# The convolution branch's second half in three passes instead of native fp32, in a chunk-causal encoder layer on eight cores

## The chip, the cores and the metric

The kernel runs on the 8 cores of one Trainium2 chip, the same program on each, with no exchange between cores. The time of a run is that of the slowest core on the device, in microseconds (us). Before the change it was 761.48 us, the median of 3 runs (761.17 to 761.58).

Engines are named as the profile names them: PE is the matrix engine (PEld its weight loads), DVE the vector engine, ACT the scalar engine, POOL the GpSimd engine, SP the engine that issues most of the DMAs.

## The reference, cut to what matters

One layer on 1024 rows of 1024 columns, in fp32. Each core takes 128 rows of its own.

```
x = x + 0.5 * swiglu(rms_norm(x) ...)                      # first feed-forward
h = rms_norm(x); proj = h @ w_in                           # all branches and gates
y_conv = silu(layer_norm(depthwise_conv(a * sigmoid(g)))) @ conv_w_pw     # 512 -> 1024
y_att  = chunked_attention(q, k, v) @ att_w_o
y_mem  = memory_attention(mq, ...) @ mem_w_o
y = gate0 * y_conv + gate1 * y_att + gate2 * y_mem         # sigmoid gates
x = x + y @ w_out
x = x + 0.5 * swiglu(rms_norm(x) ...)                      # second feed-forward
out = rms_norm(x)
```

The change lies between the branches' projections (`@ conv_w_pw`, `@ att_w_o`, `@ mem_w_o`), the gated sum `y`, and `y @ w_out`.

## The kernel before, in words

**Units.** The weights come as a stream of 512 KB units of 128 x 1024 values, which SP loads in the order in which PE uses them. Behind the first feed-forward they are numbered from 0. Units 56 to 67 (`U_MIX`) belong to the six half branches, two units each: conv, mem and att for columns 0 to 511 of `y`, then mem, att and conv for columns 512 to 1023. Units 68 to 75 (`U_OUT`) are `w_out`, and from 76 (`U_FFN2`) the second feed-forward follows. The conv branch's second half is units 66 and 67.

**Two ways to multiply.** A unit that is cut goes in three passes (`step`, L668 to L672): ACT rounds it to a high part (`split_hi`, L1165, `w_hi`), DVE subtracts that from the unit for a low part (`cut_lo`, L505, `w_lo`), and PE multiplies high by high, high by low and low by high. A unit in `PLAIN` (L224) is not cut: PE multiplies it in native fp32 straight from where it was loaded, which the trace shows as two records a matmul. Before the change, 66 and 67 (`last_branch`, L1035) and 68, 69, 70 and 75 of `w_out` are plain.

**Four slots.** `w_hi` and `w_lo` have `CUT` = 4 slots each, and unit u takes slot u mod 4. So ACT may write a unit's high part only when PE has used the last cut unit before it in the same slot (`cut_before`, L232, and the wait on `w_used`, L1161). For unit 71 that is unit 63 before the change, since 67 is plain.

**What sets the order.** The order on each engine is written out by hand, and each engine works through its list strictly as written, so that an instruction that waits holds all behind it. Around the change:

- PE: `branch(0)` to `branch(4)`, then the last branch with `turn_y(0)` in its middle (four transposes of the first half of `y`, which wait for `mix(2)`), then `w_out` by `OUT_ORDER` (L1077). I call its steps n = 0 to 7, on units 68 to 75. n = 0 waits for ACT's copy `yt` of the turned rows, n = 2 comes behind `turn_y(1)`, which waits for `mix(5)`, and n = 3 waits for `yt_lo` and for the low part of unit 71.
- DVE: `mix(i)` (L1980) multiplies branch i by its gate and adds it to `y`; `mix(0)` and `mix(3)` are one instruction, the others two. Low parts stand between them (`split_lo`).
- ACT: high parts and the gates' sigmoids, then `yt` and `yt_hi`, the copies of the turned `y` (L1503, L1506).

**Loads.** Each load of SP waits until the slot that it fills is free: for a cut unit its low part is awaited, for a plain unit its use by PE (L618 to L635). Sixteen units are on their way or in use at a time.

Of the kernel before, what the change touches and what calls it, by code (L numbers as in the profile page):

```python
# [74 lines left out]
U_CONV = U_MV + 4  # L75
U_Q = U_CONV + 2 * CT
# [4 lines left out]
U_MIX = U_GATE + 24  # L81
# [4 lines left out]
CUT = 4  # L86
# [121 lines left out]
def raw_slot(u):  # L208

    if u < U_WIDE:  # L210
        return u % RAW, u - RAW if u >= RAW else None
    i = (u - U_WIDE) % (2 * RAW)
    return (RAW + i if i < RAW else (U_WIDE + i) % RAW), u - 2 * RAW if u >= U_WIDE + RAW else None


def raw_count(u):

    return ((F_UNITS // F_RAW if raw_slot(u)[0] < F_RAW else 0)
            + sum(raw_slot(v)[0] == raw_slot(u)[0] for v in range(u + 1)))
# [1 line left out]

PLAIN = {*range(U_CONV, U_Q), U_OUT - 2, U_OUT - 1, U_OUT, U_OUT + 1, U_OUT + 2, U_OUT + 7}  # L224


def is_cut(u):
# [24 lines left out]
def program(nc, a, y_out):  # L252
    bias_rows = nc.dram_tensor("bias_rows", (HEADS, P, LOC), F32, kind="Internal").ap()
    with ExitStack() as ctx:
# [159 lines left out]
        def bank(b):  # L414
            return ps[:, b * BANK:(b + 1) * BANK]
# [77 lines left out]
        def raw(u):  # L493

            i = raw_slot(u)[0]
            return in_two(w_raw[:, i, :]) if i < RAW else w_wide[:, 2 * (i - RAW):2 * (i - RAW) + 2, 0:PIECE]
# [170 lines left out]
        def _(pe):  # L667
# [346 lines left out]
            def turn_y(c):  # L1014
                pe.wait_ge(y_done, 3 * c + 3)
                for i in range(4):
                    k = 4 * c + i
                    mm = nc.tensor.transpose(bank(6 + c)[:, i * P:(i + 1) * P], y[:, k * P:(k + 1) * P], ident[:])
                mm.then_inc(y_turned, 1)

            def branch(i):

                operand = {CONV_BRANCH: (ct_hi, ct_lo), MEM_BRANCH: (om_hi, om_lo), ATT_BRANCH: (o_hi, o_lo)}[MIX[i][0]]
                if i < 3:

                    pe.wait_ge(logits_done, 4 + i)
                for j in range(2):
                    u = U_MIX + 2 * i + j
                    lo_wait(pe, u)
                    for k in range(2):  # L1030
                        mm = step(bank(MIX_BANK[i]), both(*operand, ALL, 2 * j + k), weight(u, k * BANK, BANK),
                                  j == 0 and k == 0, j == 1 and k == 1)
                    mm.then_inc(w_used, 1)

            def last_branch():  # L1035

                for j in range(2):
                    if j == 1:
                        turn_y(0)
                    u = U_OUT - 2 + j  # L1040
                    pe.wait_ge(w_loaded[raw_slot(u)[0]], 16 * raw_count(u))
                    for k in range(2):
                        mm = nc.tensor.matmul(bank(MIX_BANK[5]), ct[:, 2 * j + k, :], raw(u)[:, k, :],  # L1043
                                              start=j == 0 and k == 0, stop=j == 1 and k == 1)
                    mm.then_inc(w_used, 1)

            for n in range(ITEMS + 1):
# [17 lines left out]
            branch(2)  # L1065
            branch(3)
            branch(4)
            last_branch()

            def turn_res(c):  # L1070
                pe.wait_ge(h2_done, c + 1)
# [80 lines left out]
        def _(act):  # L1152
            cut_to = [0]

            def split_hi(n):

                for u in filter(is_cut, range(cut_to[0], min(n, UNITS))):
                    act.wait_ge(w_loaded[raw_slot(u)[0]], 16 * raw_count(u))
                    if u >= CUT:

                        act.wait_ge(w_used, cut_before(u) + 1)  # L1161
                    else:

                        act.wait_ge(f_used, min(len(ALL_PIECES) - F_CUT + 2 * (u + 1), len(ALL_PIECES)))
                    nc.scalar.activation(in_two(w_hi[:, u % CUT, :]), raw(u), ACT.Copy).then_inc(w_hi_done, 1)  # L1165
                cut_to[0] = max(cut_to[0], n)
# [331 lines left out]
                nc.scalar.activation(gates[:, gate_cols(i)], gates[:, gate_cols(i)], ACT.Sigmoid).then_inc(sig_done, 1)  # L1498


            split_hi(U_OUT + 4)
            act.wait_ge(y_turned, 1)
            copy(yt[:].rearrange("p k c -> p (k c)"), bank(6), yt_done)  # L1503
            split_hi(U_FFN2 - 1)
# [73 lines left out]
        def _(dve):  # L1578
            cut_to = [0]

            def split_lo(n):

                for u in range(cut_to[0], min(n, UNITS)):
                    if is_cut(u) and lo_on_vector(u):
                        cut_lo(dve, nc.vector, u, w_lo_dve)
                cut_to[0] = max(cut_to[0], n)
# [393 lines left out]
            def mix(i):  # L1980
                s = slice(MIX[i][1] * BANK, (MIX[i][1] + 1) * BANK)
                sig, src = gates[:, gate_cols(i)], bank(MIX_BANK[i])
                dve.wait_ge(w_used, U_MIX + 2 * i + 2)
                dve.wait_ge(sig_done, i + 1)
                if i % 3 == 0:
                    nc.vector.tensor_tensor(y[:, s], sig, src, ALU.mult).then_inc(y_done, 1)
                else:

                    dve.wait_ge(y_done, i)
                    nc.vector.tensor_tensor(y_part[:], sig, src, ALU.mult).then_inc(y_part_done, 1)  # L1990
                    dve.wait_ge(y_part_done, i - i // 3)
                    nc.vector.tensor_tensor(y[:, s], y[:, s], y_part[:], ALU.add).then_inc(y_done, 1)
# [2 lines left out]
            cut_out(probs_of(ITEMS - 1)[0])  # L1995
            split_lo(U_MIX + 2 + CUT)
            mix(0)
            split_lo(U_MIX + 6 + CUT)
            for i in range(1, 4):
                mix(i)  # L2000
            split_lo(U_OUT + 4)
            mix(4)
            split_lo(U_OUT + 5)
# [191 lines left out]
```

## Time and profile before

| What | Value |
|---|---|
| Median of 3 runs | 761.48 us (761.17 to 761.58) |
| Profiled execution, its own time | 762.09 us |
| Its span (first to last instruction, slowest core, core 0) | 760.3 us; the eight cores 757.9 to 760.3 us |
| PE busy | 748.5 us, 98% of the span, 4414 matmul records |
| DVE, ACT, POOL busy | 637.1, 403.2 and 306.2 us |
| Conv branch's second half on PE (L1043) | 8 records, the first at 640.4 us |
| Weight units loaded | 153 into `w_raw`, 54 into `w_wide`, 512 KB each |

The span is what the trace covers; the run's own time has 1.8 us more around it. Of a matmul the profile models the end, so that PE's rate is read from the starts of its records and not from their lengths. A row of the timeline merges instructions of one line that follow each other without a gap (x4); its second number is the length of the whole row. In brackets stands the engine's idle time ahead of the row and what ended it.

### The profile page before, as it was taken

Reading aid. Unit: us, or ns where it says so; the run is one execution under the profiler, and the core shown is the slowest. Engines: PE = TensorE matmul, PEld = TensorE weight load, DVE = VectorE, ACT = ScalarE, POOL = GpSimd, SP = SyncE. Lnnn points to the kernel's source line nnn. Section 1 sums busy time; section 2 is a strip of 40 time slices with the busy share of each in tenths; the row PEclk is TensorE's granted clock in tenths of the full one; section 3 lists DMA queues with packets and bytes.
Section 4 is the critical chain, followed back from the end, with each engine's and each line's share of the span. In section 5 each row is a group of like instructions: output and inputs, shape, how many; then the busy total and the mean of one; then the engine's idle time right before and its main releaser. Section 6 shows DMA issues by size and latency. Waiting matters only on the chain.

```text
span 760.3 us, 11868 instructions; the slowest of 8 cores (757.9 to 760.3 us)
## 1 busy us (share of the span) xinstructions
PE 748.5 (98%) x4414; PEld 680.6 (90%) x4414; DVE 637.1 (84%) x885; ACT 403.2 (53%) x639; POOL 306.2 (40%) x212
## 2 busy tenths in 40 slices
PE   7999999999999999999999999999999999999996
PEld 5789999999999999999999998989887777678885
DVE  3889989998989898989797788799668778799996
ACT  3644464444343434353535355552267777688885
POOL 0348886868686868685968600000000000000000
PEclk9999999999999999999999999999999999999999
DMA  8347140404030403131312376694229998899992
GB/s 248 117 141 229 47 158 10 156 12 141 27 139 28 140 28 124 44 112 56 110 58 92 104 220 226 217 287 156 61 71 302 333 299 285 293 319 316 321 317 93
DMA packets 41697, 122.29 MB, mean 161 GB/s; under 512 B 3880, under 2 KB 4008, under 8 KB 41384
## 3 DMA queue, kind: packets, MB, share of 16 engines
q1 hardware_dynamic: 38304, 111.95, 45.6%
q10 hardware_dynamic: 3336, 9.59, 4.3%
q8 instruction: 35, 0.57, 0.3%
q14 instruction: 22, 0.18, 0.1%
HBM read 121.00 MB, written 3.15 MB: 163 GB/s over the span
## 4 chain that ended last, share of the span: by engine, by line
PE 91%; DVE 4%; DMA 2%; issue 2%; ACT 1%; SPq 0%; DVEq 0%; ACTq 0%
PE ps L670 26%; PE ps L672 26%; PE ps L671 26%; PE ps L726 3%; PE ps L857 2%; PE ps L929 1%; DMA x<-x_in 1%; PE ps L1010 1%; DVE w_lo L505 1%; DMA w_raw<-weights 1%; PE ps L1095 1%; ACT w_hi L1165 1%; PE ps L987 1%; PE ps L1043 0%; PE ps L1120 0%
## 5 line engine op out<-in xcount | busy, mean ns | idle before, releaser
L670 PE MATMUL ps<-s_hi,f_hi 128*128 128x320 f32 x560 | 173.2, 309 | 0.0
L672 PE MATMUL ps<-s_hi,f_lo 128*128 128x320 f32 x560 | 172.9, 309 | 0.0
L671 PE MATMUL ps<-s_lo,f_hi 128*128 128x320 f32 x560 | 172.9, 309 | 0.0
L569 POOL TENSOR_TENSOR f_lo<-w_raw,f_hi 128x512 fp32r<-128x512 f32 x84 | 122.5, 1472 | 22.1 <-ACT f_hi L1174 22.0
L670 PE MATMUL ps<-hid_hi,f_hi 128*128 128x320 f32 x352 | 109.5, 311 | 0.6 <-DVE x L1760 0.3
L672 PE MATMUL ps<-hid_hi,f_lo 128*128 128x320 f32 x352 | 108.7, 309 | 0.0
L671 PE MATMUL ps<-hid_lo,f_hi 128*128 128x320 f32 x352 | 108.7, 309 | 0.0
L670 PEld LDWEIGHTS ps<-s_hi,f_hi 128*128 128x128 f32 x560 | 105.1, 188 | 0.1
L671 PEld LDWEIGHTS ps<-s_lo,f_hi 128*128 128x128 f32 x560 | 105.1, 188 | 0.1
L672 PEld LDWEIGHTS ps<-s_hi,f_lo 128*128 128x128 f32 x560 | 105.1, 188 | 0.0
L505 DVE TENSOR_TENSOR w_lo<-w_raw,w_hi 128x1024 fp32r<-128x1024 f32 x75 | 90.5, 1221 | 7.3 <-ACT w_hi L1165 5.9
L1174 ACT ACTIVATE f_hi<-w_raw 128x512 fp32r<-128x512 f32 x84 | 52.6, 629 | 82.5 <-PE ps L672 82.5
L569 POOL TENSOR_TENSOR f_lo<-sums_a,f_hi 128x512 fp32r<-128x512 f32 x50 | 76.1, 1533 | 47.7 <-ACT f_hi L1174 47.6
L1165 ACT ACTIVATE w_hi<-w_raw 128x1024 fp32r<-128x1024 f32 x75 | 78.7, 1055 | 18.7 <-PE ps L672 14.3
L1760 DVE SCALAR_TENSOR_TENSOR x<-ps,x 128x640 f32<-128x640 f32 x88 | 69.4, 814 | 18.6 <-PE ps L672 18.5
L569 POOL TENSOR_TENSOR f_lo<-sums_b,f_hi 128x512 fp32r<-128x512 f32 x50 | 74.0, 1492 | 22.3 <-ACT f_hi L1174 22.2
L1638 DVE TENSOR_TENSOR sums_a<-w_raw 128x512 f32<-128x512 f32 x50 | 70.2, 1413 | 9.1 <-POOL f_lo L569 7.3
L1638 DVE TENSOR_TENSOR sums_b<-w_raw 128x512 f32<-128x512 f32 x50 | 69.8, 1406 | 9.2 <-POOL f_lo L569 9.2
L505 DVE TENSOR_TENSOR w_lo<-w_wide,w_hi 128x1024 fp32r<-128x1024 f32 x53 | 63.9, 1222 | 8.0 <-ACT w_hi L1165 6.8
L670 PEld LDWEIGHTS ps<-hid_hi,f_hi 128*128 128x128 f32 x352 | 66.1, 188 | 1.1 <-DVE up_value L1671 0.6
L671 PEld LDWEIGHTS ps<-hid_lo,f_hi 128*128 128x128 f32 x352 | 66.1, 188 | 0.0
L672 PEld LDWEIGHTS ps<-hid_hi,f_lo 128*128 128x128 f32 x352 | 66.1, 188 | 0.0
(232 smaller groups left out, 1476.1 us busy)
## 6 DMA issues: line engine op xcount, KB each, us to landing
w_raw<-weights SPq DMA_DIRECT2D x153, 512.0 KB, 6.9
w_wide<-weights SPq DMA_DIRECT2D x54, 512.0 KB, 10.2
x<-x_in SPq DMA_DIRECT2D x8, 320.0 KB, 9.1
bias_rows<-rel_ext ACTq DMA_DIRECT2D x1, 2560.0 KB
bias<-bias_rows ACTq DMA_DIRECT2D x8, 320.0 KB, 7.1
gates<-b_gate ACTq DMA_DIRECT2D x1, 1536.0 KB, 10.9
mem_tok<-mem_in ACTq DMA_DIRECT2D x1, 1024.0 KB, 7.5
w_raw<-weights SPq DMA_DIRECT2D x2, 256.0 KB, 5.3
```

The source lines that it names most:

```text
L505: ops.tensor_tensor(in_two(w_lo[:, u % CUT, :]), raw(u), in_two(w_hi[:, u % CUT, :].bitcast(F32)), ALU.subtract).then_inc(done, 1)
L569: nc.gpsimd.tensor_tensor(f_lo[:, f_slot(p), :], whole_piece(p)[0], f_hi[:, f_slot(p), :].bitcast(F32), ALU.subtract).then_inc(f_lo_done, 1)
L670: nc.tensor.matmul(dst, sh, mh, start=start, stop=False)
L671: nc.tensor.matmul(dst, sh, ml, start=False, stop=False)
L672: return nc.tensor.matmul(dst, sl, mh, start=False, stop=stop)
L726: mm = nc.tensor.matmul(bank(n)[:, 0:HN], w_raw[:, s, k * P:(k + 1) * P], gained[:, k, half * HN:(half + 1) * HN], start=k == 0, stop=k == ...
L857: mm = nc.tensor.matmul(bank(t)[:, i * GATE_AT:i * GATE_AT + CROWS], w_raw[:, raw_slot(u)[0], k * P:(k + 1) * P], scaled[1][:, k, HN - CRO ...
L929: mm = nc.tensor.matmul(bank(3 + i)[:, 0:HN], qt[r, t, :], keys[r, t, i * HN:(i + 1) * HN], start=True, stop=True)
L1165: nc.scalar.activation(in_two(w_hi[:, u % CUT, :]), raw(u), ACT.Copy).then_inc(w_hi_done, 1)
L1174: nc.scalar.activation(dst, src, ACT.Copy, scale=scale).then_inc(done, 1)
L1638: nc.vector.tensor_tensor(sum_of(q), b0, b1, ALU.add if op == "add" else ALU.subtract).then_inc(f_sum_done, 1)
L1760: nc.vector.scalar_tensor_tensor(out=split(x[:, d, :]), in0=halves(2 * ((d + 2) % 4)), scalar=0.5, in1=split(x[:, d, :]), op0=ALU.mult, op ...
```

## The change

Units 66 and 67 are taken out of `PLAIN`, so that they are cut like the other branches' units. `last_branch` goes, `branch(5)` takes its place with `turn_y(0)` in its middle as before. ACT makes two more high parts, and its copy `yt` now stands ahead of the high part of unit 71 (and of 72 to 74, as before). DVE makes two more low parts: unit 66's behind that of 65 and ahead of `mix(1)`, unit 67's between `mix(2)` and `mix(3)`. Since 67 is now cut and shares slot 3 with 71, and 66 slot 2 with 70 and 74, the high part of unit 71 now waits until PE has used unit 67, and that of 74 until it has used 66. The loads of units 82 and 83 wait for the low parts of 66 and 67, where they waited for PE.

```
-PLAIN = {*range(U_CONV, U_Q), U_OUT - 2, U_OUT - 1, U_OUT, U_OUT + 1, U_OUT + 2, U_OUT + 7}
+PLAIN = {*range(U_CONV, U_Q), U_OUT, U_OUT + 1, U_OUT + 2, U_OUT + 7}
...
                 for j in range(2):
+                    if i == 5 and j == 1:
+                        turn_y(0)
                     u = U_MIX + 2 * i + j
                     lo_wait(pe, u)
...
-            def last_branch():
-
-                for j in range(2):
-                    if j == 1:
-                        turn_y(0)
-                    u = U_OUT - 2 + j
-                    pe.wait_ge(w_loaded[raw_slot(u)[0]], 16 * raw_count(u))
-                    for k in range(2):
-                        mm = nc.tensor.matmul(bank(MIX_BANK[5]), ct[:, 2 * j + k, :], raw(u)[:, k, :],
-                                              start=j == 0 and k == 0, stop=j == 1 and k == 1)
-                    mm.then_inc(w_used, 1)
...
-            last_branch()
+            branch(5)
...
-            split_hi(U_OUT + 4)
+            split_hi(U_OUT)
             act.wait_ge(y_turned, 1)
             copy(yt[:].rearrange("p k c -> p (k c)"), bank(6), yt_done)
             split_hi(U_FFN2 - 1)
...
             mix(0)
-            split_lo(U_MIX + 6 + CUT)
-            for i in range(1, 4):
-                mix(i)
+            split_lo(U_MIX + 7 + CUT)
+            mix(1)
+            mix(2)
+            split_lo(U_OUT)
+            mix(3)
             split_lo(U_OUT + 4)
             mix(4)
             split_lo(U_OUT + 5)
```

On DVE, from behind `mix(0)` to behind the low part of unit 71, before the change (`w_lo` are low parts; `y<-gates` is a mix of one instruction, `y_part` and the `y<-y,y_part` after it are a mix of two):

```order
L505 TENSOR_TENSOR w_lo<-w_wide,w_hi 128x1024 [waits w_hi_done] x2
L505 TENSOR_TENSOR w_lo<-w_raw,w_hi 128x1024 [waits w_hi_done] x2
L1990 TENSOR_TENSOR y_part<-gates,ps 128x512 [waits y_done,sig_done,w_used]
L1992 TENSOR_TENSOR y<-y,y_part 128x512 [waits y_part_done]
L1990 TENSOR_TENSOR y_part<-gates,ps 128x512 [waits y_done,sig_done,w_used]
L1992 TENSOR_TENSOR y<-y,y_part 128x512 [waits y_part_done]
L1986 TENSOR_TENSOR y<-gates,ps 128x512 [waits sig_done,w_used]
L505 TENSOR_TENSOR w_lo<-w_raw,w_hi 128x1024 [waits w_hi_done]
L1990 TENSOR_TENSOR y_part<-gates,ps 128x512 [waits y_done,sig_done,w_used]
L1992 TENSOR_TENSOR y<-y,y_part 128x512 [waits y_part_done]
```

The same stretch on DVE after it:

```order
L505 TENSOR_TENSOR w_lo<-w_wide,w_hi 128x1024 [waits w_hi_done] x2
L505 TENSOR_TENSOR w_lo<-w_raw,w_hi 128x1024 [waits w_hi_done] x3
L1980 TENSOR_TENSOR y_part<-gates,ps 128x512 [waits y_done,sig_done,w_used]
L1982 TENSOR_TENSOR y<-y,y_part 128x512 [waits y_part_done]
L1980 TENSOR_TENSOR y_part<-gates,ps 128x512 [waits y_done,sig_done,w_used]
L1982 TENSOR_TENSOR y<-y,y_part 128x512 [waits y_part_done]
L505 TENSOR_TENSOR w_lo<-w_raw,w_hi 128x1024 [waits w_hi_done]
L1976 TENSOR_TENSOR y<-gates,ps 128x512 [waits sig_done,w_used]
L505 TENSOR_TENSOR w_lo<-w_raw,w_hi 128x1024 [waits w_hi_done]
L1980 TENSOR_TENSOR y_part<-gates,ps 128x512 [waits y_done,sig_done,w_used]
L1982 TENSOR_TENSOR y<-y,y_part 128x512 [waits y_part_done]
```

Unit 66's low part is the third of the x3, unit 67's stands ahead of `mix(3)` (L1976), and unit 71's has kept its place ahead of `mix(4)`.

On ACT, from the high part of unit 65 to `yt_hi`, before the change (`w_loaded2` is unit 66, `w_loaded3` unit 67, `w_loaded7` to `w_loaded10` units 71 to 74):

```order
L1165 ACTIVATE w_hi<-w_raw 128x1024 [waits w_used,w_loaded1]
L1498 ACTIVATE gates<-gates 128x512 [waits logits_done]
L1165 ACTIVATE w_hi<-w_raw 128x1024 [waits w_used,w_loaded7]
L1174 ACTIVATE yt<-ps 128x512 [waits y_turned]
L1165 ACTIVATE w_hi<-w_wide 128x1024 [waits w_used,w_loaded8]
L1165 ACTIVATE w_hi<-w_wide 128x1024 [waits w_used,w_loaded9]
L1165 ACTIVATE w_hi<-w_wide 128x1024 [waits w_used,w_loaded10]
L1174 ACTIVATE yt_hi<-ps 128x512 [waits y_turned]
```

And after it:

```order
L1155 ACTIVATE w_hi<-w_raw 128x1024 [waits w_used,w_loaded1]
L1488 ACTIVATE gates<-gates 128x512 [waits logits_done]
L1155 ACTIVATE w_hi<-w_raw 128x1024 [waits w_used,w_loaded2]
L1155 ACTIVATE w_hi<-w_raw 128x1024 [waits w_used,w_loaded3]
L1164 ACTIVATE yt<-ps 128x512 [waits y_turned]
L1155 ACTIVATE w_hi<-w_raw 128x1024 [waits w_used,w_loaded7]
L1155 ACTIVATE w_hi<-w_wide 128x1024 [waits w_used,w_loaded8]
L1155 ACTIVATE w_hi<-w_wide 128x1024 [waits w_used,w_loaded9]
L1155 ACTIVATE w_hi<-w_wide 128x1024 [waits w_used,w_loaded10]
L1164 ACTIVATE yt_hi<-ps 128x512 [waits y_turned]
```

The high part of unit 71 has moved from ahead of `yt` to behind it, and 66 and 67 stand where it stood.

## Rows read from the trace of the kernel before

**Rows 1.** The page's chain of waits: shares of the span by engine.

```profile
PE 91%; DVE 4%; DMA 2%; issue 2%; ACT 1%; SPq 0%; DVEq 0%; ACTq 0%
```

**Rows 2.** Timeline of PE: start us, length us, engine, line, what, count.

```profile
637.36 0.40 PE L672 MATMUL ps<-w_hi,om_lo 128*128 128x512 f32 x1
...
640.39 1.88 PE L1043 MATMUL ps<-w_raw,ct 128*128 128x512 f32 x4
642.11 0.60 PE L1018 MATMUL ps<-ident,y 128*128 128x128 f32 x4
642.55 1.88 PE L1043 MATMUL ps<-w_raw,ct 128*128 128x512 f32 x4
644.27 3.60 PE L1095 MATMUL ps<-w_raw,yt 128*128 128x512 f32 x8
647.70 0.60 PE L1018 MATMUL ps<-ident,y 128*128 128x128 f32 x4
...
650.13 0.39 PE L671 MATMUL ps<-w_lo,yt_hi 128*128 128x512 f32 x1
```

**Rows 3.** Timeline of DVE.

```profile
635.70 2.35 DVE L505 TENSOR_TENSOR w_lo<-w_raw,w_hi 128x1024 fp32r<-128x1024 f32 x2
637.97 0.68 DVE L1990 TENSOR_TENSOR y_part<-gates,ps 128x512 f32<-128x512 f32 x1
...
640.23 0.69 DVE L1992 TENSOR_TENSOR y<-y,y_part 128x512 f32<-128x512 f32 x1
640.84 0.68 DVE L1986 TENSOR_TENSOR y<-gates,ps 128x512 f32<-128x512 f32 x1
641.44 1.22 DVE L505 TENSOR_TENSOR w_lo<-w_raw,w_hi 128x1024 fp32r<-128x1024 f32 x1
642.57 0.68 DVE L1990 TENSOR_TENSOR y_part<-gates,ps 128x512 f32<-128x512 f32 x1
643.28 0.69 DVE L1992 TENSOR_TENSOR y<-y,y_part 128x512 f32<-128x512 f32 x1
644.32 1.22 DVE L505 TENSOR_TENSOR w_lo<-w_wide,w_hi 128x1024 fp32r<-128x1024 f32 x1 [0.34 <-ACT w_hi L1165]
645.46 0.68 DVE L1990 TENSOR_TENSOR y_part<-gates,ps 128x512 f32<-128x512 f32 x1
646.18 0.69 DVE L1992 TENSOR_TENSOR y<-y,y_part 128x512 f32<-128x512 f32 x1
646.79 2.35 DVE L505 TENSOR_TENSOR w_lo<-w_wide,w_hi 128x1024 fp32r<-128x1024 f32 x2
649.06 0.68 DVE L1589 TENSOR_TENSOR yt_lo<-ps,yt_hi 128x512 fp32r<-128x512 f32 x1
```

**Rows 4.** Timeline of ACT.

```profile
636.31 0.61 ACT L1498 ACTIVATE gates<-gates 128x512 f32<-128x512 f32 x1
637.85 1.06 ACT L1165 ACTIVATE w_hi<-w_raw 128x1024 fp32r<-128x1024 f32 x1 [0.93 <-PE ps L672]
642.75 0.60 ACT L1174 ACTIVATE yt<-ps 128x512 f32<-128x512 f32 x1 [3.83 <-PE ps L1018]
643.24 2.94 ACT L1165 ACTIVATE w_hi<-w_wide 128x1024 fp32r<-128x1024 f32 x3
```

**Rows 5.** Waits in 655 to 760 us: who <- for whom, us, times, longest.

```profile
ACT w_hi L1165 <- PE ps L672: 6.1, 18, 0.3
```

**Rows 6.** Windows: engines' busy us (instructions), PEclk, DMA share, GB/s (core 0).

```profile
680.00:700.00 20.00, 20.00 (x89) 16.12 (x88) 18.61 (x20) 16.40 (x19) 0.00 (x0) 1.00 1.00 320
```

**Rows 7.** The same view of core 2, near its start.

```profile
9.18:11.16 1.98, 0.00 (x1) 0.00 (x0) 0.55 (x1) 0.01 (x1) 0.00 (x0) 1.00 0.97 292
11.42:14.83 3.41, 3.41 (x7) 2.06 (x7) 2.47 (x4) 1.90 (x2) 0.00 (x0) 0.50 0.99 303
```

**Rows 8.** The same view of core 0, near its start.

```profile
9.46:11.23 1.77, 0.00 (x1) 0.00 (x1) 0.55 (x1) 0.00 (x0) 0.00 (x0) 1.00 0.93 308
11.23:15.22 3.99, 3.73 (x12) 2.09 (x12) 2.57 (x5) 1.90 (x2) 0.00 (x0) 1.00 0.99 317
```

## The prediction

> **What bounds the kernel now.** I read the chain of waits first: PE holds 91% of it [rows 1], so the kernel is as long as PE's list plus the few waits in it. Then I read the stretch that the change touches, 634 to 656 us, engine by engine. On PE [rows 2] the starts follow each other without a hole through the last branch and the first three steps of `w_out`. From the last pass of unit 63 (637.36) to the first plain record (640.39) there are 13 passes, so a three-pass unit's pass takes 3.03 / 13 = 0.233 us. A plain matmul is two records: four of them fill 644.27 to 647.70, 0.857 us each. Both turns of `y` follow without a wait, 0.44 us each (642.11 to 642.55 is the first). DVE [rows 3] is nearly full there, and its results come just in time: `mix(5)` ends at 646.18 + 0.69 = 646.87 and PE turns its half at 647.70; `yt_lo` ends at 649.06 + 0.68 = 649.74 and PE's second pass on it starts at 650.13, so the first began in effect at 649.90. That is the place to watch: PE has 0.8 us in hand at the second turn and nothing at `yt_lo`. ACT [rows 4] has idle time, 3.83 us ahead of `yt` alone.
>
> **What the change does to PE alone.** Four plain matmuls (4 x 0.857 = 3.43 us) become 12 passes (12 x 0.233 = 2.80 us): 0.63 us less, if PE waits for nothing new [rows 2].
>
> **Two high parts on ACT.** Each takes 1.05 us [rows 4]. Unit 66's follows the last sigmoid (636.31 + 0.52 for the next start, at 636.9) and needs PE to be through unit 62, which it is. Unit 67's starts where unit 71's did, at 637.85, since it waits for the same use of unit 63, and ends at 638.9. Idle time covers both: no cost. The `yt` copy is in time as well, since nothing now stands between it and the turn.
>
> **The low part of unit 66 ahead of `mix(1)`.** DVE begins an instruction about 0.08 us before the former's end (unit 65's low part ends at 635.70 + 2.35 = 638.05, `mix(1)` begins at 637.97 [rows 3]). One low part of 1.22 us thus moves all behind it by 1.14: `mix(1)` begins at 639.11 and `mix(2)`, which ended at 640.23 + 0.69 = 640.92, ends at 642.06. PE, quicker now, has done unit 66's passes at 640.39 + 6 x 0.233 = 641.79 and waits for `mix(2)` some 0.3 us. With a restart of 0.16 us (from the end of `yt_lo` at 649.74 to 649.90 [rows 2, 3]) and the turn's 0.44 it is at unit 67 by 642.66.
>
> **The low part of unit 67 between the mixes.** It begins at 641.98 and ends at 643.20; its PE passes begin 0.16 later, at 643.36, which is a second wait of 0.7 us. They end at 643.36 + 1.40 = 644.76. Step n = 0 began at 644.27 [rows 2], so here PE is 0.5 us late: the 0.63 gained have become a loss.
>
> **The wait that is new.** This is the large term. Unit 71's high part now needs PE to have used unit 67. The last pass begins at 644.76 - 0.23 = 644.53 and signals at its end 0.40 later, 644.93; ACT began 0.09 after such a signal (637.36 + 0.40 = 637.76 to 637.85 [rows 2, 4]), so it starts at 645.02 and ends at 646.08, 7.2 us later than it did (637.85 + 1.06 = 638.91). Behind it on ACT stand the high parts of 72 to 74, which are then ready before DVE asks. On DVE unit 71's low part still stands ahead of `mix(4)`. DVE is free at 643.80 (`mix(3)` begins 1.14 behind the start of unit 67's low part, at 643.12) and stands 2.3 us until the high part is there. Behind the waiting instruction are `mix(4)`, the low part of 72, `mix(5)`, the low parts of 73 and 74 and `yt_lo`, though `mix(4)` has had its operands since unit 65 was used, and PE waits for `mix(5)` and `yt_lo`. With the lengths of [rows 3]: low part of 71 from 646.11 to 647.33; `mix(4)` from 647.25, its add 0.71 later, 647.96; low part of 72 0.61 behind that (as 646.18 to 646.79), 648.57; `mix(5)` 1.14 later, 649.71, its add 650.43, ending at 651.12; the low parts of 73 and 74 from 651.04; `yt_lo` 2.27 later (646.79 to 649.06), 653.31, ending at 653.99.
>
> PE meanwhile: n = 0 and 1 take 3.43 us, to 648.19. It stands until 651.12, 2.9 us, then restarts, turns and does n = 2: 0.16 + 0.44 + 1.71, to 653.43. It stands again until `yt_lo` and begins n = 3 in effect at 653.99 + 0.16 = 654.15 in place of 649.90: **4.25 us later**. I check this on DVE: `yt_lo` moves from 649.06 to 653.31, the same.
>
> **Is it given back later?** Behind n = 3 PE is hardly ever idle, and what waits there waits for PE. The loads of units 86 and later start some 3.6 us later, since 86 waits for PE's use of unit 70 (n = 2 ended near 649.8, now 653.4). That is less than the 4.25 by which PE needs them later. Those of 82 and 83 start earlier, which gains nothing, since nothing waits for them. So the term stands whole.
>
> **PE's clock.** The trace of before has no hole of 2.9 us in the middle of PE's work, so I bound its effect from both sides. On core 2 PE stood 1.98 us near the start, and the granted clock was then 0.50 for 3.41 us, which is the 1.2 GHz level; on core 0 it stood 1.77 us and the clock stayed at 1.00 [rows 7, 8]. 2.9 us is longer than either, so I take a fall as the likelier. The price: in 3.41 us at half speed PE does 1.7 us less work. If the low stretch covers the restart and n = 2, the 0.7 us for which PE would wait for `yt_lo` hide part of it: 1.0 us. If 1.2 us of it lie in the hole itself, 1.1 us less work and 0.4 left. If it comes late, up to 1.7. Nothing is the other end (no fall); a gain is excluded, as the clock is already at its upper level, 2.4 GHz [rows 6]. I take 0.8, near the middle.
> The Trainium skill ("TensorE: Matmul & The Clock Gate", section "Loop structure matters more than you think") counts a wait between bursts of matmuls as what throttles PE's clock, and core 2's rows agree. By that rule the hole costs twice, and the sum would be the one with the fall; by core 0's rows it would be the one without.
>
> **Sum.** 4.25 + 0.8 = 5.05 us. Against the profiled execution's own time, 762.09 (span 760.3 and 1.8 around it), that is 767.1; that execution was 0.6 over the median of the runs, so for a median I add it to 761.48: **766.5 us**. Which core ends last may change if the fall costs each a different amount; cores 0 and 4 are 0.4 us apart, which moves the maximum by less than that.
>
> **Rivals.**
> - *The wait, but no fall of the clock.* 761.48 + 4.25 = 765.7. For it: core 0's rows. Against: the hole is 1.1 us longer than that.
> - *The stream of weights absorbs it (not slower).* The second feed-forward's loads run at DMA share 1.00 and 320 GB/s [rows 6]. If the stream set the pace there, a late PE would find its units all ready and catch up until the stream's own end; from a hold of 4.25 us in the stream's favour on, all is absorbed, and the time would be 761.5. Against: ACT's 18 waits ahead of high parts in 655 to 760 are for PE (6.1 us in sum [rows 5]), none for a DMA, so PE is what paces.
> - *DVE's order costs nothing (the change gives its gain).* Only if unit 71's high part were ready before DVE reached its low part, that is if PE had used 67 by 642.7; then 761.48 - 0.63 = 760.9. Against: unit 67's own low part ends at 643.20 by the same list.
> - *Worse.* The fall comes late and the loads held back add up to half a microsecond: 761.48 + 4.25 + 1.7 + 0.5 = 767.9.
>
> **How the numbers follow.** Forecast (wait and fall, 766.5) 0.57; wait without fall (765.7) 0.34; worse 0.04; absorbed or gained 0.05. The range: below, the no-fall case less 0.6 for restarts and waits that I may have over-sized (each of the six hand-overs between engines is priced at 0.03 to 0.16); above, the forecast with the late fall's 1.7 in place of 0.8. So 765.1 to 767.5. A measurement of this kernel tells about 0.2%, 1.5 us, from no change: slower 0.95, within 0.2% 0.035 (the absorbed and half-absorbed cases, and the gain of 0.63, which lies inside), faster 0.015.
>
> **What the profile after would show.** PE: no native record between unit 65 and n = 0; holes of some 0.3 us ahead of the first turn, 0.7 ahead of unit 67's passes, 2.8 to 2.9 ahead of the second turn, ended by DVE's `y`, and 0.7 or none ahead of n = 3 (none if the clock fell). DVE: idle of 2.3 us ahead of unit 71's low part, ended by ACT's `w_hi`. ACT: idle of 1.6 us ahead of unit 71's high part, ended by PE. `yt_lo` starts 12.9 us after the last branch's first matmul, where it was 8.7. A granted clock of 0.50 on most cores for a stretch between 650 and 656 us. I would be wrong if DVE shows no idle ahead of unit 71's low part, if PE's waits in the second feed-forward shrink by microseconds, or if the second hole is well under 2 us.

## The result, and the profile after

The changed kernel takes **766.50 us**, the median of 6 runs (766.34 to 766.88), beside 761.58 us for the kernel before (6 runs, 761.17 to 761.66). The ratio is 1.0065 (95% interval 1.0054 to 1.0076): the change costs 4.9 us. The forecast was 766.5 us in a range of 765.1 to 767.5. Runs in which the cores of one die or both fell behind at a lower granted clock, and took some per cent longer, are left out of every median and ratio here.

In the profiled execution (766.88 us, span 765.1 us) core 6 ended last. The view of the cores, with each core's span and mean granted clock:

```profile
core 0: 763.4 us, clock 0.999
...
core 4: 764.5 us, clock 0.993
core 5: 764.9 us, clock 0.997
core 6: 765.1 us, clock 0.997
```

The page's chain of waits, which answers to [rows 1]:

```profile
PE 79%; DVE 9%; issue 3%; POOL 3%; ACT 2%; DMA 2%; SPq 0%; DVEq 0%; ACTq 0%
```

PE's share has gone from 91% to 79%. That is not time lost, for 12% of the span would be 92 us, and PE is busy for 98% of the span in both profiles: a chain that leaves PE once, followed back, may stay with the other engines for long stretches in which PE was busy as well. It only says that PE's list alone no longer leads to the end. The view that lists it in order of time, for core 6 from 643 to 653 us, shows where it leaves PE (start, length, what; "issue" is time that the profile explains by no wait):

```profile
644.25 0.25 PE ps L672
...
644.59 1.06 ACT w_hi L1155
...
645.67 0.06 DVE w_lo L505
645.74 1.08 issue
646.82 0.69 DVE y_part L1980
...
649.99 0.70 DVE y L1982
650.69 0.04 issue
650.74 0.66 PE ps L1018 x4
```

PE's last pass on unit 67 releases ACT's high part of unit 71, that releases DVE's low part of 71, and DVE's list down to `mix(5)` releases PE's second turn. Before, this whole stretch of the chain was PE's own. The three engines of the same core, in the columns of [rows 2 to 4]; first PE:

```profile
639.97 0.40 PE L670 MATMUL ps<-w_hi,ct_hi 128*128 128x512 f32 x1
...
641.14 0.40 PE L672 MATMUL ps<-w_hi,ct_lo 128*128 128x512 f32 x1
641.69 0.66 PE L1018 MATMUL ps<-ident,y 128*128 128x128 f32 x4 [0.15 <-DVE y L1982]
642.83 0.50 PE L670 MATMUL ps<-w_hi,ct_hi 128*128 128x512 f32 x1 [0.48 <-DVE w_lo L505]
643.16 0.40 PE L671 MATMUL ps<-w_lo,ct_hi 128*128 128x512 f32 x1
...
644.33 3.60 PE L1085 MATMUL ps<-w_raw,yt 128*128 128x512 f32 x8
650.74 0.66 PE L1018 MATMUL ps<-ident,y 128*128 128x128 f32 x4 [2.81 <-DVE y L1982]
651.23 3.07 PE L1085 MATMUL ps<-w_raw,yt 128*128 128x512 f32 x4
...
654.52 0.63 PE L671 MATMUL ps<-w_lo,yt_hi 128*128 128x512 f32 x1
```

Then DVE:

```profile
635.28 3.49 DVE L505 TENSOR_TENSOR w_lo<-w_raw,w_hi 128x1024 fp32r<-128x1024 f32 x3
...
640.95 0.69 DVE L1982 TENSOR_TENSOR y<-y,y_part 128x512 f32<-128x512 f32 x1
641.56 1.22 DVE L505 TENSOR_TENSOR w_lo<-w_raw,w_hi 128x1024 fp32r<-128x1024 f32 x1
642.69 0.68 DVE L1976 TENSOR_TENSOR y<-gates,ps 128x512 f32<-128x512 f32 x1
645.67 1.22 DVE L505 TENSOR_TENSOR w_lo<-w_raw,w_hi 128x1024 fp32r<-128x1024 f32 x1 [2.31 <-ACT w_hi L1155]
...
649.99 0.69 DVE L1982 TENSOR_TENSOR y<-y,y_part 128x512 f32<-128x512 f32 x1
650.60 2.35 DVE L505 TENSOR_TENSOR w_lo<-w_wide,w_hi 128x1024 fp32r<-128x1024 f32 x2
652.87 0.68 DVE L1579 TENSOR_TENSOR yt_lo<-ps,yt_hi 128x512 fp32r<-128x512 f32 x1
```

And ACT:

```profile
636.41 2.09 ACT L1155 ACTIVATE w_hi<-w_raw 128x1024 fp32r<-128x1024 f32 x2
642.39 0.60 ACT L1164 ACTIVATE yt<-ps 128x512 f32<-128x512 f32 x1 [3.89 <-PE ps L1018]
644.59 1.06 ACT L1155 ACTIVATE w_hi<-w_raw 128x1024 fp32r<-128x1024 f32 x1 [1.60 <-PE ps L672]
645.55 2.93 ACT L1155 ACTIVATE w_hi<-w_wide 128x1024 fp32r<-128x1024 f32 x3
```

Each of the three has one long bracket that [rows 2 to 4] do not have: ACT stands 1.60 us for PE, DVE 2.31 us for ACT, PE 2.81 us for DVE. Each is the cause of the next. (PE's two shorter ones, 0.15 and 0.48 us, are the waits for the added low parts.)

**A common measure.** The cores reach this place some 2 us apart, so from here on I count from the start of the last branch's first matmul on each core (639.97 on core 6; 640.39 on core 0 before). Four marks serve: n = 0 (its first matmul), `yt_lo`, n = 3 (its second pass: in the trace of before the first starts 0.34 us ahead of it, 649.79 to 650.13, where passes in a row are 0.23 apart), and the end of the last instruction that computes.

| From the last branch's first matmul, us | n = 0 | `yt_lo` | n = 3 | end |
|---|---|---|---|---|
| Before, all 8 cores | 3.87 | 8.66 to 8.67 | 9.74 | 116.79 to 116.94 |
| After, cores 0, 1, 2, 7 (clock stays) | 4.34 to 4.36 | 12.88 to 12.91 | 13.96 to 13.99 | 121.04 to 121.18 |
| After, cores 3, 5, 6 (clock falls for 3.41 us) | 4.35 to 4.36 | 12.89 to 12.90 | 14.55 to 14.90 | 121.96 to 122.09 |
| After, core 4 (clock falls for 6.83 us) | 4.35 | 12.89 | 15.51 | 123.17 |

On the cores whose clock stays up, n = 3 is 4.24 us late, and the end is as late: nothing is given back over the 107 us that follow. The others lose about another 0.9 us, core 4 some 2.0. The windows view shows the clock (columns as in [rows 6]), on cores 6, 4 and 0:

```profile
651.79:655.20 3.41, 3.41 (x7) 1.63 (x6) 1.76 (x3) 1.72 (x3) 0.00 (x0) 0.50 0.02 7
```

```profile
648.23:655.06 6.83, 6.10 (x13) 3.65 (x14) 3.55 (x4) 2.08 (x3) 0.00 (x0) 0.50 0.26 82
```

```profile
649.96:655.00 5.04, 4.54 (x17) 2.86 (x18) 2.81 (x3) 2.08 (x3) 0.00 (x0) 1.00 0.40 132
```

Core 6 came to the last branch latest (639.97) and also fell, so it sets the time. Core 4 lost most but had come there 1.8 us earlier. The rows also show when the clock fell: on core 6 at 651.79, 1.05 us after PE had gone back to work at the second turn (650.74), so that the low stretch covers n = 2; on core 4 inside the hole.

### The profile page after: what moved, and what is told of

Read it like the earlier page. It is cut to its first block, busy times and chain, and to the rows that moved or that the text cites. A ratio compares the mean times of both kernels' runs of the same rounds, so it can differ in the third digit from the quotient of the medians.

```text
span 765.1 us, 11882 instructions; the slowest of 8 cores (762.4 to 765.1 us)
## 1 busy us (share of the span) xinstructions
PE 750.1 (98%) x4418; PEld 681.5 (89%) x4418; DVE 639.7 (84%) x887; ACT 405.3 (53%) x641; POOL 307.0 (40%) x212
## 4 chain that ended last, share of the span: by engine, by line
PE 79%; DVE 9%; issue 3%; POOL 3%; ACT 2%; DMA 2%; SPq 0%; DVEq 0%; ACTq 0%
PE ps L670 23%; PE ps L671 23%; PE ps L672 23%; POOL f_lo L569 2%; DVE w_lo L505 2%; PE ps L857 2%; PE ps L726 2%; PE ps L929 1%; DMA x<-x_in 1%; ACT w_hi L1155 1%; DMA w_raw<-weights 1%; PE ps L1010 1%; DVE s_lo L563 1%; PE ps L987 1%; PE ps L1085 1%
## 5 line engine op out<-in xcount | busy, mean ns | idle before, releaser
L505 DVE TENSOR_TENSOR w_lo<-w_raw,w_hi 128x1024 fp32r<-128x1024 f32 x77 | 92.9, 1222 | 9.6 <-ACT w_hi L1155 8.2
L1155 ACT ACTIVATE w_hi<-w_raw 128x1024 fp32r<-128x1024 f32 x77 | 80.9, 1054 | 19.2 <-PE ps L672 15.0
```

The source lines that it names most:

```text
L505: ops.tensor_tensor(in_two(w_lo[:, u % CUT, :]), raw(u), in_two(w_hi[:, u % CUT, :].bitcast(F32)), ALU.subtract).then_inc(done, 1)
```

## The experiments

The theory is the prediction's: the new wait of unit 71's high part, passed on by DVE's written order, makes n = 3 late by 4.2 us, and the hole that it leaves in PE's work drops the clock for the rest. The rivals: that DVE's two more low parts are the cause (its load, not its order), that the move of the copy `yt` matters, and that the fall of the clock has another cause.

The first four kernels ran on a chip on which all cores were granted 0.81 of the clock in stretches of 3 to 15 us, around this place too (but for two cores of the wait alone), and the kernel before took 767.99 us (12 runs). As a slower PE hides part of PE's waits, I ran the same four kernels again on another chip, where before took 761.39 us (8 runs); each is told with its repetition. The table has their marks on that chip, and of the two kernels of a third chip (before: 761.26 us, 16 runs).

| From the last branch's first matmul, us | n = 0 | `yt_lo` | n = 3 | end |
|---|---|---|---|---|
| Mixes first | 4.34 to 4.36 | 9.04 to 9.06 | 10.16 to 10.18 | 117.21 to 117.36 |
| Wait alone, clock stays (cores 0, 1, 5) | 3.87 | 12.42 | 13.49 | 120.55 to 120.57 |
| Wait alone, clock falls (the other five) | 3.87 | 12.41 to 12.42 | 13.96 to 14.42 | 121.34 to 121.61 |
| Only unit 66 cut | 3.93 | 9.36 to 9.37 | 10.44 to 10.45 | 117.49 to 117.64 |
| Busy hole | 4.35 to 4.36 | 12.89 to 12.91 | 13.96 to 13.98 | 121.04 to 121.18 |
| Copy left behind | 6.34 to 6.36 | 12.89 to 12.92 | 13.97 to 14.00 | 121.02 to 121.19 |
| Unit 67 with POOL | 3.70 to 3.71 | 8.40 to 8.41 | 9.52 to 9.53 | 116.58 to 116.73 |

### The mixes ahead of the waiting low part

The changed kernel with DVE's list written in another order; nothing else differs. `mix(4)` and `mix(5)` go ahead of unit 71's low part, and the low parts of 73 and 74 go behind `yt_lo`.

```
             mix(3)
-            split_lo(U_OUT + 4)
             mix(4)
-            split_lo(U_OUT + 5)
             mix(5)
-            split_lo(U_FFN2 - 1)
+            split_lo(U_OUT + 5)
             ...
             cut(yt_lo[:] ..., yt_lo_done)
+            split_lo(U_FFN2 - 1)
```

> The changed kernel, with DVE's order altered alone: mix(4) and mix(5) now stand ahead of the low part of unit 71, and the low parts of 73 and 74 behind yt_lo. ACT's wait of unit 71's high part on PE's use of unit 67 stays. Theory (the wait costs only because mix(4), mix(5) and yt_lo stand behind the waiting low part): DVE's idle of 2.3 us ahead of that low part goes, PE's hole of 2.8 us ahead of the second turn goes, the second pass of step n = 3 starts 10.2 us behind the last branch's first pass (9.7 in the kernel before, 14.0 in the changed one where the clock stays up), the clock falls on no core, and the time is 761.6 + 0.5 = 762.1 us. Rival 1 (two more low parts on a full DVE are what costs): DVE's work is as long as before, so the time stays within 1 us of the changed kernel's 766.5. Rival 2 (the later high parts and loads cost by themselves): at least 2 us of the 4.9 stay, 763.6 or more.

> The first experiment once more, since in its call PE's granted clock stood at 0.81 for stretches of 6 to 15 us on every core, also in this place, which hid waits of PE. On a chip without that: theory (mix(4), mix(5) and yt_lo behind the waiting low part are the cost): no hole of PE ahead of the second turn, no idle of DVE over 0.5 us ahead of the low part of unit 71, the second pass of n = 3 at 10.2 us behind the last branch's first pass (9.74 before, 13.98 in the changed kernel without a fall), no fall of the clock, 0.5 us over the kernel before. Rival (DVE's two more low parts): within 1 us of the changed kernel, 4 us or more over the kernel before.

Measured: first 767.81 us (9 runs), ratio 0.9992 (0.9982 to 1.0002), then 761.94 us (10 runs), ratio 1.0006 (0.9995 to 1.0017). No difference from before can be told. In the second trace DVE's mixes no longer stand behind the wait:

```profile
643.01 0.69 DVE L1980 TENSOR_TENSOR y_part<-gates,ps 128x512 f32<-128x512 f32 x1
...
645.28 0.69 DVE L1982 TENSOR_TENSOR y<-y,y_part 128x512 f32<-128x512 f32 x1
645.89 1.22 DVE L505 TENSOR_TENSOR w_lo<-w_raw,w_hi 128x1024 fp32r<-128x1024 f32 x1
647.03 1.22 DVE L505 TENSOR_TENSOR w_lo<-w_wide,w_hi 128x1024 fp32r<-128x1024 f32 x1
648.54 0.69 DVE L1579 TENSOR_TENSOR yt_lo<-ps,yt_hi 128x512 fp32r<-128x512 f32 x1 [0.29 <-ACT yt_hi L1164]
649.15 2.35 DVE L505 TENSOR_TENSOR w_lo<-w_wide,w_hi 128x1024 fp32r<-128x1024 f32 x2
```

and PE's second turn follows without a bracket:

```profile
643.84 3.60 PE L1085 MATMUL ps<-w_raw,yt 128*128 128x512 f32 x8
647.27 0.60 PE L1018 MATMUL ps<-ident,y 128*128 128x128 f32 x4
```

Unit 71's high part waits for PE as in the changed kernel, all low parts are still made, and n = 3 is 0.43 us late in place of 4.24. So the order of DVE's list is worth 3.81 us, with the same wait on ACT and the same work on DVE.

How much of that is the mixes the run does not separate, for the new order also takes two low parts from in front of `yt_lo`. An estimate from the rows: with these two left there, `yt_lo` would start at 647.03 + 1.14 + 2.27 = 650.44 (1.14 for the low part of 72, 2.27 for the two, as before the change), which is 10.94 us from the first matmul of this core (639.50). That lies midway between the 12.90 of the changed kernel and the 9.04 here, so each of the two moves would give about half. In the first run the clock at 0.81 left little to read:

```profile
639.94:655.04 15.10, 14.71 (x48) 9.25 (x47) 11.72 (x14) 6.58 (x8) 0.00 (x0) 0.81 0.80 275
```

### The new wait alone, in the kernel before

The kernel before, whose units 66 and 67 stay plain; only unit 71's high part waits for PE's use of unit 67, and the copy `yt` stands ahead of it.

```
-                        act.wait_ge(w_used, cut_before(u) + 1)
+                        act.wait_ge(w_used, U_OUT if u == U_OUT + 3 else cut_before(u) + 1)
...
-            split_hi(U_OUT + 4)
+            split_hi(U_OUT)
             act.wait_ge(y_turned, 1)
```

> The kernel before, units 66 and 67 in native fp32 as there, with one thing added: the high part of unit 71 waits until PE has used unit 67, and the copy yt stands ahead of it on ACT. No high part, low part or pass is added. Theory (the wait behind which the mixes stand is the large term): DVE idles 4 us ahead of unit 71's low part, PE stands some 2.9 us ahead of the second turn, the second pass of step n = 3 starts 13.5 us behind the last branch's first matmul (9.7 before), 3.8 us late; with the clock at its lower level on some cores 0.4 to 1 us more: 765.4 to 766.3 us. Rival 1 (the two more high and low parts are what costs): nothing of that work is here, so the time is within 0.5 us of 761.6. Rival 2 (half and half): about 764.

> The second experiment once more, for the same reason: the kernel before with nothing but the wait of unit 71's high part on PE's use of unit 67. Theory: the second pass of n = 3 at 13.5 us where the clock stays up (core 2 of the first try had 13.49), 3.75 us late, later by 0.4 to 1 where the clock falls in the hole; 3.8 to 4.8 us over the kernel before. Rival (the added high and low parts are the cost): within 0.5 us of the kernel before.

Measured: 772.49 us (4 runs), ratio 1.0055 (1.0040 to 1.0071); repeated, 765.82 and 766.66 us (2 runs), ratio 1.0063 (1.0039 to 1.0087). The wait alone, with no low part added, makes the kernel as slow as the whole change, as far as the times can tell. Its DVE and PE rows in the repeated run:

```profile
644.75 1.23 DVE L505 TENSOR_TENSOR w_lo<-w_raw,w_hi 128x1024 fp32r<-128x1024 f32 x1 [4.09 <-ACT w_hi L1165]
```

```profile
649.82 0.66 PE L1018 MATMUL ps<-ident,y 128*128 128x128 f32 x4 [2.82 <-DVE y L1992]
```

n = 0 is as before (3.87), n = 3 is 3.75 us late where the clock stays. It fell on five cores (on six in the first run), and these end 0.8 to 1.1 us after the other three.

### Only unit 66 cut

The changed kernel with unit 67 plain again, so that 71 has no new wait; the copy stands where it stood before.

```
-PLAIN = {*range(U_CONV, U_Q), U_OUT, U_OUT + 1, U_OUT + 2, U_OUT + 7}
+PLAIN = {*range(U_CONV, U_Q), U_OUT - 1, U_OUT, U_OUT + 1, U_OUT + 2, U_OUT + 7}
...
-            split_hi(U_OUT)
+            split_hi(U_OUT + 4)
```

> Half of the change: unit 66 is cut and goes in three passes, its low part ahead of mix(1) as in the changed kernel, unit 67 stays native, and the high part of unit 71 stays ahead of the copy yt, so that it waits for unit 63 as before. Theory (one low part moves DVE's list by 1.1 us, of which slack takes a part, and the large term is the wait on unit 67): no idle of DVE ahead of unit 71's low part, PE waits 0.15 us ahead of the first turn and some 0.5 us for yt_lo; the second pass of n = 3 starts 10.4 us behind the last branch's first pass (9.7 before), so 0.7 us late, no fall of the clock, about 762.3 us. Rival (the loss is DVE's work, in proportion to the low parts): half of 4.24, 11.9 us in place of 10.4, about 763.7.

> The third experiment once more, for the same reason: unit 66 cut, unit 67 native, no wait on 67. Theory: no hole ahead of the second turn, the second pass of n = 3 at 10.4 us, 0.7 us late by the low part's 1.14 us on DVE. Rival (loss in proportion to the low parts): 11.9 us.

Measured, one run each: 767.9 us beside 767.99, and 763.09 beside 761.39. One run each can't carry a difference in time; the trace can. No hole at the second turn, and one at n = 3:

```profile
650.96 0.50 PE L670 MATMUL ps<-w_hi,yt_hi 128*128 128x512 f32 x1 [0.43 <-DVE yt_lo L1586]
```

n = 3 is 0.71 us late on all cores: one low part more in DVE's list makes `yt_lo` late by 0.7 (9.37 for 8.66). That is the price of one low part where no new wait stands in DVE's list.

Two low parts would cost more than twice that. The second would find no slack left, so that both without the wait come to an estimated 0.71 + 1.14 = 1.85 us with DVE's list as it is (no run has this). The two costs overlap rather than add: in the changed kernel most of the load lies where DVE would stand anyway, 2.31 us ahead of unit 71's low part in place of 4.09 with the wait alone, and the load adds only 4.24 - 3.75 = 0.49 us to the wait.

### Work for PE in the hole

The changed kernel with ten matmuls ahead of the second turn, whose result nobody reads (they go to a bank that is free then).

```
                 elif n == 2:
+                    for _ in range(10):
+                        nc.tensor.matmul(bank(2), ct_hi[:, 0, :], ct_hi[:].rearrange("p t c -> p (t c)"),
+                                         start=True, stop=True)
                     turn_y(1)
```

> The changed kernel, with ten passes of 128 x 512 added on PE ahead of the second turn, whose product nobody reads: they fill 2.3 of the 2.8 us for which PE stands there, and hold up nothing, since the turn waits longer. Theory (the hole lets the granted clock fall on some cores, and that is the rest of the loss on the core that ends last): the granted clock is 1.00 on all cores through this stretch, the second pass of n = 3 starts 14.0 us behind the last branch's first pass on all cores, the ends spread no more than in the kernel before, and the time is 761.6 + 4.2 = 765.8 us, 0.7 below the changed kernel. Rival (the fall has another cause, such as the unit's loads or chance): the clock is at 0.50 in this stretch on about half of the cores again, and the time is 766.5 as before.

> The fourth experiment once more, for the same reason: the changed kernel with ten passes on PE in the hole. Theory: the granted clock stays at 1.00 on all cores through this stretch, the second pass of n = 3 is at 13.98 us on all cores, all ends lie 121.0 to 121.2 us behind the last branch's first pass, 4.2 us over the kernel before. Rival (the fall has another cause): 0.50 on some cores in this stretch, 4.9 us over the kernel before.

Measured: 771.3 us (4 runs), ratio 1.0041 (1.0026 to 1.0056); repeated, 765.68 us (4 runs, 765.45 to 766.49), ratio 1.0058 (1.0040 to 1.0075). In the repeated run's timeline of PE the filler takes up the hole to the last half microsecond:

```profile
647.15 2.85 PE L1072 MATMUL ps<-ct_hi 128*128 128x512 f32 x10
650.53 0.66 PE L1018 MATMUL ps<-ident,y 128*128 128x128 f32 x4 [0.53 <-DVE y L1985]
```

and the windows view of that core gives the clock over it:

```profile
647.00:651.10 4.10, 3.58 (x17) 2.45 (x16) 4.03 (x6) 1.28 (x2) 0.00 (x0) 1.00 0.75 259
```

The clock fell to 0.50 on no core at this place, nor in the first run, so on none of 16 cores; where the hole stood, in the changed kernel and the two runs of the wait alone, it fell on 15 of 24. All eight end where the four of the changed kernel do whose clock stayed up (121.04 to 121.18). The wait is as long as ever, so the fall comes of PE standing, and it is what the changed kernel loses beyond 4.2 us. The times point the same way (4.3 us over before here, 4.9 there), but their intervals overlap; it is the traces that separate the two.

### The copy left behind unit 71's high part

The changed kernel with ACT's `yt` where it was before.

```
-            split_hi(U_OUT)
+            split_hi(U_OUT + 4)
             act.wait_ge(y_turned, 1)
             copy(yt[:].rearrange("p k c -> p (k c)"), bank(6), yt_done)
```

> The changed kernel with the copy yt back behind the high part of unit 71 on ACT. The copy then stands behind the wait on PE's use of unit 67 and is done some 3.4 us later, and step n = 0 waits for it. Theory (everything up to the second turn lies in front of a wait of 2.8 us that mix(5) ends): n = 0 starts 2.0 us later, the hole ahead of the second turn shrinks from 2.8 to about 0.8 us, and the second pass of n = 3 still starts 14.0 us behind the last branch's first pass: the move of the copy is worth nothing here; two holes of 2.0 and 0.8 us in place of one of 2.8 leave the clock's fall likely, on fewer cores or later, so 765.7 to 767. Rival (the copy's place is on the path): 2.0 us more, n = 3 at 16.0, and 768.5.

Measured, one run: 764.98 us beside 761.26. PE now waits for the copy ahead of n = 0:

```profile
645.65 5.40 PE L1085 MATMUL ps<-w_raw,yt 128*128 128x512 f32 x8 [1.83 <-ACT yt L1164]
```

n = 0 is 2.0 us later than in the changed kernel, and n = 3 is not later at all (13.97 to 14.00): PE waits for `yt_lo` in any case, and the copy's move only decides where PE stands. Standing in two shorter holes was, in this run, the cheaper way: the clock fell on two cores only, early enough that the waits hid it:

```profile
646.46:649.87 3.41, 3.41 (x5) 1.33 (x4) 3.34 (x5) 1.97 (x3) 0.00 (x0) 0.50 0.09 10
```

That core ends at 121.02. The move of the copy thus gains nothing while unit 71's wait stands. The clock fell on four cores with the move and on two without it; one run of each does not show that the move is the reason.

### Unit 67's low part on POOL

A try at a version that beats both: unit 66 plain, unit 67 cut with its low part made by POOL, DVE's list with the mixes first.

```
-    return u < U_CONV or u >= U_Q
+    return u < U_CONV or u >= U_Q and u != U_OUT - 1
...
-PLAIN = {*range(U_CONV, U_Q), U_OUT, U_OUT + 1, U_OUT + 2, U_OUT + 7}
+PLAIN = {*range(U_CONV, U_Q), U_OUT - 2, U_OUT, U_OUT + 1, U_OUT + 2, U_OUT + 7}
...
```

> A version that draws on the reading: unit 66 stays native, unit 67 is cut, and its low part is made by POOL, which has nothing to do there, in place of DVE; on DVE mix(4) and mix(5) stand ahead of the low part of unit 71, and those of 73 and 74 behind yt_lo. Theory: a low part of 128 x 1024 takes POOL about 2.9 us (128 x 512 took 1.47), so it is ready ahead of PE, DVE gets no new work, no wait holds the mixes, and PE saves two plain matmuls against six passes, 0.31 us: the second pass of n = 3 starts 9.4 us behind the last branch's first matmul (9.7 before); 761.2 us, 0.3 below the kernel before, which a time can hardly tell but the trace can. Rival (POOL beside DVE slows both, or POOL is late): PE waits for the low part of unit 67, and n = 3 is at 10 us or later, 762 us or more.

Measured: 761.15 us (10 runs) beside 761.26, ratio 0.9998 (0.9989 to 1.0007). In the trace it is ahead of before by 0.2 us on every core (n = 3 at 9.52 to 9.53 for 9.74, the ends 116.58 to 116.73 for 116.79 to 116.94); the time can't tell that. Some 0.1 us of the gain was lost on DVE, in a way that the last section shows.

## Why the prediction was right, point by point

- **Two high parts on ACT at no cost: right.** They run back to back (636.41, 2.09 us for both) ahead of ACT's idle time.
- **Unit 66's low part ahead of `mix(1)`: right.** Predicted end of `mix(2)`, from the first matmul: 642.06 - 640.39 = 1.67. Measured: 640.95 + 0.69 - 639.97 = 1.67. The wait of 0.3 us reads 0.15 in the bracket, because a record's modelled end lies later than the engine's next possible start; in starts it is 641.69 - (639.97 + 6 x 0.233) = 0.32.
- **Unit 67's low part: right.** Its bracket has 0.48 where 0.7 was forecast, for the same reason: unit 67's second pass, at 643.16, puts the first in effect at 642.93, 2.96 from the first matmul (forecast 2.97).
- **The gain on PE becomes a loss at n = 0: right.** 4.36 for 3.87, that is 0.49 us late (forecast 0.5).
- **The new wait: right in each step.** Unit 71's high part starts at 644.59 - 639.97 = 4.62 (forecast 4.63); DVE idles 2.31 us (2.3), ACT 1.60 (1.6); `mix(5)` ends at 10.71 (10.73); `yt_lo` starts at 12.90 (12.92); the hole on PE is 2.81 (2.8 to 2.9). n = 3 is 4.24 us late (4.25). The wait alone, put into the kernel before, makes n = 3 late by 3.75 us, so this wait suffices for most of it; the other order of DVE's list, in which the wait stays, shows that the list need not pay for it.
- **Not given back: right.** The ends are 4.2 us late as n = 3 is, so the rival by which the stream of weights absorbs the delay falls.
- **The fall of the clock: the mechanism right, the size near, the spread wrong.** The forecast had a fall on most cores at 0.8 us, with 1.7 as the late end. It fell on 4 of 8 cores, on three of them at about 0.9 us, and on one for 6.83 us at a cost of 2.0, which is beyond my bound: I took the 3.41 us of [rows 7] for the length of every low stretch. The time still came out, since the slowest core was one that fell for 3.41 us. The rows that I chose also made a fall look surer than the trace did: core 4 of the same trace, shown in the last section, stood for less time than core 0 of [rows 8] and fell all the same, so that the length of a hole alone does not sort the cores. The forecast without a fall was 4.25 us over before; the kernel with the busy hole took 4.3.
- **The sum: right, its last tenths by luck.** 4.24 + 0.9 = 5.1 us by the trace of core 6. That core came to the last branch 0.4 us earlier (639.97) than core 0, the slowest before, had come (640.39), so that the spans differ by 765.1 - 760.3 = 4.8 us and the medians by 766.50 - 761.58 = 4.9. The forecast was 5.05: a fall 0.1 dearer than that and an earlier last core partly cancel, and which cores fall, and which of them is the last, I did not foresee.

**Open:** what decides which cores fall. Four of eight fell in the changed kernel, with the same hole of 2.8 us on every core, and five where the wait was alone, with the same hole again (first run: six, with holes of 2.05 us on two cores and 2.8 on the others). On three of the four the clock fell 0.6 to 1.1 us after the hole's end, on core 4 0.75 us before it; but two of the five cores of the wait alone whose clock also fell inside the hole had the usual 3.41 us, so the runs do not show why core 4's low stretch was twice as long. That the 6 runs lie within 0.6 us all the same, though the cores that fall may differ from one run to the next, would follow if some late core falls in nearly every run; that is argued, not shown.

## What to carry to other kernels

Where units share slots, a unit that newly takes a slot gives the next one in that slot a new wait: look for that one, and for what stands ready behind it on each in-order engine. Here one waiting low part ahead of two ready mixes cost 3.75 us by itself, and writing the mixes ahead of it and two low parts behind `yt_lo` gave 3.8 us back without a byte less of work. A hole in PE's work of the size seen here (2.8 us) is to be priced twice, once as the wait and once as the clock that it may drop, and a filler in the hole is a cheap way to tell the two apart.

## What the runs showed of the hardware that was not expected

**DVE beside POOL.** While POOL made unit 67's low part, an add of DVE whose two inputs are both in SBUF took 1.93 us, where it takes 0.69 otherwise. POOL's timeline in that kernel, then DVE's:

```profile
638.60 2.62 POOL L505 TENSOR_TENSOR w_lo<-w_raw,w_hi 128x1024 fp32r<-128x1024 f32 x1 [200.89 <-ACT w_hi L1162]
```

```profile
639.11 0.69 DVE L1987 TENSOR_TENSOR y_part<-gates,ps 128x512 f32<-128x512 f32 x1
639.83 1.93 DVE L1989 TENSOR_TENSOR y<-y,y_part 128x512 f32<-128x512 f32 x1
641.69 0.68 DVE L1983 TENSOR_TENSOR y<-gates,ps 128x512 f32<-128x512 f32 x1
```

The add ends at 641.76, 0.54 us after POOL (641.22), while the instruction ahead of it, with one input in PSUM (`ps`), ran in its usual 0.69 us in the midst of POOL's work. The Trainium skill ("GPSIMD Engine Reference", section "Key points") says that POOL shares its way into SBUF with DVE, and that DVE's instructions with two SBUF inputs contend for it; these rows agree. Handing the low part to POOL so cost DVE 1.2 us here; PE, whose first turn waits for that add, was 0.1 us late (641.82, 1.82 after the last branch's first matmul, where it was 642.11 - 640.39 = 1.72 before).

**The clock.** The same hole of 2.8 us dropped it to 0.50 (1.2 GHz) on some cores and not on others of the same run, for 3.41 us as a rule, and for 6.83 on one core of the changed kernel and one of the first run of the wait alone. Nor does the length of a hole alone decide it: near the start of the kernel before, PE of core 4 stood 1.14 and then 1.47 us and its clock fell, while on core 0 it stood 1.77 us and the clock stayed up [rows 8]. Core 4's second hole and the stretch after it (columns as in [rows 6]):

```profile
9.61:11.08 1.47, 0.00 (x1) 0.00 (x1) 0.55 (x1) 0.01 (x1) 0.00 (x0) 1.00 0.99 300
11.44:14.85 3.41, 3.41 (x8) 2.21 (x7) 2.54 (x5) 1.90 (x2) 0.00 (x0) 0.50 0.99 312
```

On one of the three chips of the experiments all cores were granted 0.81 for stretches of 3 to 15 us, with the same kernels that ran at 0.99 to 1.00 on the others.
